# Hybrid decoder trunk on eight cores: the order of x, weight, constant and memory loads at the stage seams

### What does this kernel compute?

```python
# D_MODEL 1024, BATCH 8, SEQ 2048, DEPTH 2, MEM_LEN 256
for l in range(DEPTH):
    h = rmsnorm(x, norm_g[l])
    proj = jnp.einsum('bsd,de->bse', h, w_in[l])
    # split into the inputs of the four branches and the gate logits
    o_sb = stick_breaking_attention(q, k, v) * silu(sb_z)          # 8 heads of 64, blocks of 128
    o_dn = rmsnorm(gated_delta_rule(cq, ck, cv, g_log, beta)) * silu(dn_z)   # after conv(4)+silu
    o_rt = head_groupnorm(retention_chunkwise(rope(q), rope(k), v)) * silu(rt_z)
    o_mem = memory_cross_attention(mem_q, mem, mem_norm_g[l], w_mem_kv[l])
    merged = sum(gates[:, :, i] * (o_i @ w_br_i[l]) for i in range(4))
    x = x + merged @ w_out[l]
return rmsnorm(x, final_norm_g)
```

### What was edited?

In the first norm, x goes to four homes, two of them new (the space of `obT` and of part of `mT`), each load in two halves with a semaphore for each; the first x tile is issued ahead of the constants. Gains and the matmul constants follow the first x tile; the other constants follow all x tiles (unit `small`). VectorE's wait for `c_m` moves from `init` to its own unit `small`, and the positions' sines and cosines come on VectorE after the norm of tile 1. In the merge stages the homes are 0, 1, 2, 0, the load of tile 0 and each output-weight load are held back by some merge steps, and the last store of each final tile goes in four parts. The memory tokens are loaded first thing in the woven stage; rotary's tables are loaded after ScalarE's turn for them. The planner's guess for the rotary swap goes from 2.8 to 5.5 us, and the rank of the fill lanes is changed by a factor 0.93.

```diff
-CV = 12
+CV = 11
...
-    def x_load(src, tc):
-        slot = P.count["x_i"] % 2
-        P.t("x_i")
-        u = P.unit("x_ld", src=src, tc=tc, slot=slot, st=P.x_free.get(slot), saved=P.x_saved.get(tc) if src else None)
-        u["ld"] = (f"x_ld{slot}", P.t(f"x_ld{slot}", 16))
+    def x_load(src, tc, slot, parts=1, us=14.0):
+        u = P.unit("x_ld", src=src, tc=tc, slot=slot, parts=parts, st=P.x_free.get(slot), saved=P.x_saved.get(tc) if src else None)
+        u["ld"] = [(f"x_ld{slot}{'ab'[j]}", P.t(f"x_ld{slot}{'ab'[j]}", 16)) for j in range(parts)]
...
-        P.at[u["ld"]] = P.clk["pe"] + 14.0
+        for j in range(parts):
+            P.at[u["ld"][j]] = P.clk["pe"] + us + 5.0 * j
...
             if N["save"]:
-                w = P.unit("x_st", l=N["l"] - 1, tc=tc, slot=s, after=[N["x"][tc, 7]] if N["l"] < DEPTH else [v["t"]])
+                if N["l"] < DEPTH:
+                    w = P.unit("x_st", l=N["l"] - 1, tc=tc, slot=s, ks=[(0, 8, N["x"][tc, 7])])
+                else:
+                    w = P.unit("x_st", l=N["l"] - 1, tc=tc, slot=s, ks=[(k, k + 2, ts[k + 1]) for k in range(0, 8, 2)])
...
+        while 1 not in N["ap"]:
+            yield lambda: 1 in N["ap"]
         yield ("dve", [], 0)
         v = P.unit("trig", ld=u["ld"], v=[("tr", P.t("tr")) for _ in range(11)])
-        P.est("dve", 7.5, [], v["v"][10])
+        P.est("dve", 6.5, [], v["v"][10])
...
             for tc in range(NT):
-                while tc >= 2 and tc - 2 not in N["ap"]:
-                    yield lambda: tc - 2 in N["ap"]
-                v = x_load(0, tc)
+                v = x_load(0, tc, tc, 2, 8.0 + 10.0 * tc)
                 N["slot"][tc] = v["slot"]
                 for k in range(8):
-                    N["x"][tc, k] = v["ld"]
+                    N["x"][tc, k] = v["ld"][k // 4]
+                if tc == 0:
+                    P.unit("gains")
                 yield ("pe", [], 0)
-
-        weave(P, [load_lane(), square_lane(N), rsqrt_lane(N), trig_lane()])
+            P.unit("small")
+
+        weave(P, [load_lane(), square_lane(N), rsqrt_lane(N), trig_lane(N)])
...
+        X["mem_ld"] = u = P.unit("mem_ld", l=l)
+        u["ld"] = ("mem_ld", P.t("mem_ld", 16))
...
-            return k - 100 if made / total < len(X["w"]) / 160 / 1.0 else k
+            return k - 100 if made / total < len(X["w"]) / 160 / 0.93 else k
...
-                P.at[u["sw"]] = P.at[u["t"]] + 2.8
+                P.at[u["sw"]] = P.at[u["t"]] + 5.5
...
-        u = P.unit("mem_ld", l=l)
-        u["ld"] = ("mem_ld", P.t("mem_ld", 16))
+        u = X["mem_ld"]
+        P.at[u["ld"]] = P.clk["act"] + 12.0
+        yield ("act", [u["ld"]], 0)
         P.unit("rt_ld", l=l, trig=P.trig, ld=P.t("rt_ld", 160))
-        yield ("act", [], 0)
         s = P.unit("mm_sq", ld=u["ld"])
...
         for ec in range(8):
-            while M.get("dc", -1) < ec:
-                yield lambda: M.get("dc", -1) >= ec
+            while M.get("dc", -1) < min(ec + 1, 7):
+                yield lambda: M.get("dc", -1) >= min(ec + 1, 7)
...
         for tc in range(NT):
-            if tc == 1:
+            slot = (0, 1, 2, 0)[tc]
+            if tc == 0:
+                while M.get("dc", -1) < 6:
+                    yield lambda: M.get("dc", -1) >= 6
+            else:
                 while not M.get("mm_over"):
                     yield lambda: M.get("mm_over")
-                P.x_free[1] = [*(P.x_free.get(1) or []), M["last"][2]]
-            while tc >= 2 and (tc - 2 not in N["ap"]):
-                yield lambda: tc - 2 in N["ap"]
-            v = x_load(M["l"], tc)
-            M["x", tc] = v["ld"]
+            if tc in (1, 2):
+                P.x_free[slot] = [*(P.x_free.get(slot) or []), M["last"][tc]]
+            if tc == 3:
+                while 0 not in N["ap"]:
+                    yield lambda: 0 in N["ap"]
+            v = x_load(M["l"], tc, slot)
...
-        xt[1] = oRT[:, :, :].rearrange("p a b -> p (a b)").bitcast(F32).rearrange("p (k t) -> p k t", k=8)
+        for t in (obT[:, :, :], oRT[:, :, :], mT[:, 0:4, :]):
+            xt.append(t.rearrange("p a b -> p (a b)").bitcast(F32).rearrange("p (k t) -> p k t", k=8))
...
@@ vector_program: init @@
-                dve.wait_ge(SE("c_m"), 112)
-                dve.tensor_copy(out=maskb[:, :], in_=dnc[:, 640:704]).then_inc(SE("c_cv"), 1)
...
+            def small(u):
+                dve.wait_ge(SE("c_m"), 112)
+                dve.tensor_copy(out=maskb[:, :], in_=dnc[:, 640:704])
+                for l in range(DEPTH):
+                    dve.tensor_scalar(out=bgh[:, l, :], in0=bgate[:, l, :], scalar1=0.5, scalar2=None, op0=ALU.mult).then_inc(SE("c_bg"), 1)
```

More of the change, by code:

```diff
@@ L307, in rsqrt_lane @@
             P.est("act", 1.32, [p["mm"], u["free"]], u["rs"], "exp")
+            ts = []
             for k in range(8):
@@ L311, in rsqrt_lane @@
                 v["t"] = ("n_ap", P.t("n_ap"))
+                ts.append(v["t"])
                 P.est("dve", 0.8, [u["rs"]], v["t"])
@@ L316, in rsqrt_lane @@
             if N["save"]:
-                w = P.unit("x_st", l=N["l"] - 1, tc=tc, slot=s, after=[N["x"][tc, 7]] if N["l"] < DEPTH else [v["t"]])
-                w["st"] = (f"x_st{s}", P.t(f"x_st{s}", 16))
+                if N["l"] < DEPTH:
+                    w = P.unit("x_st", l=N["l"] - 1, tc=tc, slot=s, ks=[(0, 8, N["x"][tc, 7])])
+                else:
+                    w = P.unit("x_st", l=N["l"] - 1, tc=tc, slot=s, ks=[(k, k + 2, ts[k + 1]) for k in range(0, 8, 2)])
+                w["st"] = (f"x_st{s}", P.t(f"x_st{s}", 16 * len(w["ks"])))
                 P.x_free[s].append(w["st"])
@@ L323, in norms, with trig_lane @@
         return dict(l=l, save=save, x={}, slot={}, p={}, mm={}, ap={}, n=0)
-    def trig_lane():
+    def trig_lane(N):
         u = P.unit("trig_ld", ld=("tr_ld", P.t("tr_ld", 16)))
+        while 1 not in N["ap"]:
+            yield lambda: 1 in N["ap"]
         yield ("dve", [], 0)
         v = P.unit("trig", ld=u["ld"], v=[("tr", P.t("tr")) for _ in range(11)])
-        P.est("dve", 7.5, [], v["v"][10])
+        P.est("dve", 6.5, [], v["v"][10])
         yield ("act", [v["v"][10]], 0, "silu")
@@ L1065, in m_lane @@
         l = X["l"]
-        u = P.unit("mem_ld", l=l)
-        u["ld"] = ("mem_ld", P.t("mem_ld", 16))
+        u = X["mem_ld"]
+        P.at[u["ld"]] = P.clk["act"] + 12.0
+        yield ("act", [u["ld"]], 0)
         P.unit("rt_ld", l=l, trig=P.trig, ld=P.t("rt_ld", 160))
-        yield ("act", [], 0)
         s = P.unit("mm_sq", ld=u["ld"])
         s["t"] = sa()
-        P.est("act", 1.9, [], s["t"])
+        P.est("act", 1.9, [u["ld"]], s["t"])
         yield ("pe", [s["t"]], 1)
@@ L1418, in x_lane @@
         for tc in range(NT):
-            if tc == 1:
+            slot = (0, 1, 2, 0)[tc]
[3 more added lines that the diff above has]
+            else:
                 while not M.get("mm_over"):
                     yield lambda: M.get("mm_over")
-                P.x_free[1] = [*(P.x_free.get(1) or []), M["last"][2]]
-            while tc >= 2 and (tc - 2 not in N["ap"]):
-                yield lambda: tc - 2 in N["ap"]
-            v = x_load(M["l"], tc)
-            M["x", tc] = v["ld"]
+            if tc in (1, 2):
[4 more added lines that the diff above has]
+            v = x_load(M["l"], tc, slot)
+            M["x", tc] = v["ld"][0]
             N["slot"][tc] = v["slot"]
@@ L1450, in xo_lane @@
                 P.est("dve", 0.78, [p["mm"], u["x"]], u["t"])
-    P.unit("init", ld=P.t("c_ld", 16 * 6), cv=P.t("c_cv", 12))
+    P.unit("init", ld=P.t("c_ld", 16 * 6), cv=P.t("c_cv", 11))
     first_norm()
@@ L1584, in build @@
             with ExitStack() as ph:
-                xt = [sb("xt0", [128, 8, TC], F32, ph), None]
+                xt = [sb("xt0", [128, 8, TC], F32, ph)]
                 wout = sb("wout", [128, 8, 8, 128], BF16, ph)
@@ L1671, in sync_program, with gains @@
         def sync_program(sp):
-            def init(u):
+            def small(u):
+                sp.dma_start(out=bgate[:, :, :], in_=bgate_d[:, :, :]).then_inc(SE("c_m"), 16)
+                sp.dma_start(out=rtsd[:, :], in_=rtsd_d[:, :]).then_inc(SE("c_m"), 16)
+                sp.dma_start(out=rtrp[:, :], in_=rtrp_d[:, :]).then_inc(SE("c_m"), 16)
+                sp.dma_start(out=retg[:, :, :], in_=retg_d[:, :, :]).then_inc(SE("c_m"), 16)
+                sp.dma_start(out=dng[:, :], in_=dng_d[:, :]).then_inc(SE("c_m"), 16)
+                sp.dma_start(out=dncw[:, :, :, :], in_=dncw_d[:, :, :, :]).then_inc(SE("c_m"), 16)
+                sp.dma_start(out=dnc[:, :], in_=dnc_d[:, :]).then_inc(SE("c_m"), 16)
+            def gains(u):
                 sp.dma_start(out=cstf, in_=cst_d[:, :, :]).then_inc(SE("c_ld"), 16)
@@ L1676, in init @@
                 sp.dma_start(out=fing[:, :], in_=fing_d[:, :]).then_inc(SE("c_g"), 16)
[L1677 to L1683, removed]
             def all_engines(u):
@@ L1691, in x_ld @@
                 after(sp, u["saved"])
```

(29 more changed lines are left out.)

### What did one profiled run look like?

One profiled execution on the slowest core, in us unless ns is written; L12 is line 12 of the kernel. 1 busy time (PEld: TensorE's weight loads), 2 busy tenths in 40 slices (PEclk: granted clock), 3 DMA queues, 4 the chain that ended last, 5 costly groups with the idle time before them and its releaser, 6 DMA issues.

```text
span 2811.9 us, 56639 instructions; the slowest of 8 cores (2787.2 to 2811.9 us)
## 1 busy us (share of the span) xinstructions
PE 2426.3 (86%) x18704; PEld 1148.7 (41%) x18704; DVE 1663.1 (59%) x2647; ACT 1729.9 (62%) x2589; POOL 495.0 (18%) x773
## 2 busy tenths in 40 slices
PE   2888889899899976999988889889888988599996
PEld 0344444444354422444433444444334443144442
DVE  3779983366445443555568898725654454255555
ACT  3657764587688896333346667538777889733322
POOL 1435432000000000111025344300000000011100
PEclk8889999999899997999989899999999999799998
DMA  5633312411322104443366231151222121154415
GB/s 149 101 51 53 50 23 69 80 37 39 66 43 50 43 32 98 75 78 74 103 166 101 39 55 31 36 113 24 59 45 55 37 52 40 40 109 87 83 47 180
DMA packets 121165, 190.68 MB, mean 68 GB/s; under 512 B 16448, under 2 KB 43328, under 8 KB 120896
## 3 DMA queue, kind: packets, MB, share of 16 engines
q0 software_dynamic: 51504, 80.40, 19.6%
q1 hardware_dynamic: 69392, 106.67, 12.2%
HBM read 216.02 MB, written 42.34 MB: 92 GB/s over the span
## 4 chain that ended last, share of the span: by engine, by line
PE 55%; DVE 14%; issue 10%; ACT 9%; DMA 8%; SPq 2%; POOL 1%; DVEq 1%; ACTq 0%; POOLq 0%
PE ps L2661 12%; PE ps L2651 12%; PE ps L2856 7%; PE ps L2673 4%; DVE s_dacc L2115 3%; PE ps L2694 2%; PE ps L2703 2%; PE ps L2681 2%; PE ps L2865 2%; PE ps L2712 2%; DMA s_rtw<-s_rtk 2%; ACT s_wv L1977 2%; PE ps L2463 2%; ACT s_ez L1963 2%; SPq L1727 1%
## 5 line engine op out<-in xcount | busy, mean ns | idle before, releaser
L2661 PE MATMUL ps<-s_hT,s_wb 128*128 128x512 bf16 x1920 | 512.5, 394 | 33.9 <-DVE s_rscm L2354 14.1
L2651 PE MATMUL ps<-s_hT,s_wb 128*128 128x512 bf16 x1536 | 362.8, 379 | 0.7 <-DVE s_macc L2403 0.7
L1963 ACT ACTIVATE s_ez<-ps 128x1024 f32<-128x1024 f32 (+2 forms) x320 | 286.0, 894 | 116.8 <-PE ps L2685 57.0
L1977 ACT ACTIVATE s_wv<-ps 128x1024 bf16<-128x1024 f32 (+2 forms) x320 | 284.0, 893 | 72.6 <-PE ps L2694 69.4
L2054 ACT ACTIVATE s_sg<-ps,s_bgh 128x512 f32<-128x512 f32 x192 | 129.4, 684 | 302.8 <-PE ps L2651 302.8
L1751 POOL DMA_DIRECT2D s_wb<-w_in x252 | 138.1, 549 | 957.7 <-PE ps L2651 258.4
L2266 DVE TENSOR_TENSOR s_run<-s_run,s_spb 128x1024 bf16<-128x1024 bf16 (+3 forms) x288 | 174.1, 605 | 222.3 <-ACT s_spb L1970 163.5
L1970 ACT ACTIVATE s_spb<-s_ez 128x1024 bf16<-128x1024 f32 (+2 forms) x320 | 298.0, 931 | 5.3
L2661 PEld LDWEIGHTS ps<-s_hT,s_wb 128*128 128x128 bf16 x1920 | 173.8, 100 | 246.7 <-issue 90.5
L2463 PE MATMUL ps<-s_hT,s_wb 128*128 128x512 bf16 x1024 | 250.5, 398 | 23.6 <-DMA s_wb<-w_in 10.3
L2115 DVE SCALAR_TENSOR_TENSOR s_dacc<-s_dxin,s_dncw,s_dacc 128x512 f32<-128x512 f32 x288 | 238.7, 840 | 25.8 <-ACT s_dacc L1875 13.8
(11 more groups left out here) (261 smaller groups left out, 3788.4 us busy)
## 6 DMA issues: line engine op xcount, KB each, us to landing
s_wb<-w_in POOLq DMA_DIRECT2D x252, 256.0 KB, 4.5
gs<-s_gst SPq DMA_DIRECT2D x64, 256.0 KB, 2.6
s_kg<-gs SPq DMA_DIRECT2D x64, 256.0 KB, 6.5
s_xt<-xT SPq DMA_DIRECT2D x4, 2048.0 KB, 12.3
s_oRT<-xT SPq DMA_DIRECT2D x4, 2048.0 KB, 9.7
zs<-s_zst SPq DMA_DIRECT2D x64, 128.0 KB, 1.9
s_zst<-zs SPq DMA_DIRECT2D x64, 128.0 KB, 2.5
s_rtw<-s_rtk SPq DMA_DIRECT2D x128, 64.0 KB, 2.0
```

Source lines behind the costliest of these rows:

```text
L1963: act.activation(out=ez[s][:, :, c0:], in_=pst[:, 2 * s:2 * s + 2, c0:], func=AF.Exp)._wait_ge(*S_(u["z"])).then_inc(SE("sb_e"), 1)
L1977: act.activation(out=wv[s][:, :, c0:], in_=pst[:, 2 * s:2 * s + 2, c0:], func=AF.Exp)._wait_ge(*S_(u["tri"])).then_inc(SE("sb_w"), 1)
L2651: i = pe.matmul(ps[b][:, :], lhsT=wb(w)[:, k, :], rhs=hT[:, k, tsl(u)], start=(k == 0), stop=(k == 7))
L2661: i = pe.matmul(ps[b][:, :], lhsT=wb(w)[:, k, :], rhs=hT[:, k, tsl(u)], start=(k == 0), stop=(k == 7))
```

### How long did it take before?

| | |
|---|---|
| median of 3 runs | 2816.18 us |
| the profiled execution, its own time | 2813.46 us |
| its span, slowest core (core 2) | 2811.9 us |
| spans of the eight cores | 2787.2 to 2811.9 us |
| granted TensorE clock, mean by core | 0.937 to 0.941 |
| first norm ends, VectorE enters the barrier | 72.8 us |
| layer 2's norm ends, VectorE enters the barrier | 1439.2 us |
| last store issued | 2804.7 us |

### What happened to the run time?

Change in run time: -3.0%.

The changed kernel took 2725.75, 2730.16 and 2731.51 us; the ratio to the kernel before is 0.9696 (95% interval 0.9674 to 0.9718), about 85 us of 2815 won.

What follows compares the result with a forecast made beforehand. TensorE (86% busy) was taken to bound most of the kernel, the change acting at the seams. Start +6, end -10, layer seam -3, memory tokens -8 and woven stage -5 sum to -20, so 2796 us, range 2773 to 2816.

Steps and rivals of the forecast that it cites:

- The new guess for the swap and the earlier fill reorder the woven stage: Woven stage: the planner's new swap guess and earlier fill change the order; 5 us won, give or take 15.
- The start: First norm: VectorE waits for c_m behind all of x, so the norm ends near 79 instead of 72.8; 6 us lost.
- The end: Last stretch: tile 3's x arrives early, TensorE runs on, the last quarter's store is shorter; 10 us won.
- The seam between the layers: Between the layers: only 8.5 us of TensorE work was left after 1422; about 3 us won.
- The memory tokens: ScalarE's idle wait during their load: TensorE regains at most 5 us in each layer, 8 together.

Runs made afterwards that it cites:

- the earlier fill alone: The kernel before with only the rank factor of the fill lanes changed from 1.0 to 0.93; 2819.11 us, ratio 1.0009.

### Why was the prediction wrong?

**The outcome and its main cause.** The time fell by 3.0% (ratio 0.9696, 0.9674 to 0.9718); 2796 us was forecast, 0.7% less, and nothing under 2773. The largest single cause is one number of the planner, its guess for the time that the rotary swap takes, raised from 2.8 to 5.5 us: alone it took the kernel to 2778.58 us (ratio 0.9863, 38 us). With the output-weight loads and the merge's first load of x held back as well, the kernel took 2752 to 2759 us (ratio 0.9791, 59 us). The mechanism is one of order: VectorE works its list in order, and with the old guess it stood still at the reader of the swapped rows, 83.9 us in all on core 7.

**The step that failed: "The new guess for the swap and the earlier fill reorder the woven stage; I estimate 5 us won, give or take 15".** The term was not worked out from rows. The trace before had its size: VectorE waited 83.9 us on core 7 (78.3 on core 2) for the swap, up to 5.2 us at a time, and the real time from the writer of the swapped rows to their reader was 3.9 to 6.8 us, 4.2 in the median of 32, where the planner held 2.8. With the new guess alone it puts 4.0 instructions in between in place of 2.4 and the waits fall to 20.0 us on core 7; with the whole change they fall to 12.6 us, and the two woven stages are 43 us shorter. With the earlier fill alone the time did not move (ratio 1.0009, 0.9995 to 1.0023). The page before also lists the swap with 2% of the chain that ended last, some 56 us of 2812, beside 1% for its issue line.

**The missing term: the start of the merge.** The forecast sum has nothing for the output-weight loads, which the change holds back by one merge step each. The gap between the last log-sum matmul of the woven stage and the first gate matmul fell from 22.1 and 21.1 us to 10.0 and 10.0 on core 7, 23 us in both layers (20 in the mean of the cores). Before, the branch weights stood behind an output-weight load that may not be issued ahead of the barrier, and TensorE stood still 13.3 us for them in the first layer. Holding the output weights back alone cut the gap to 9 us but won nothing that can be told from zero (ratio 0.9984, 0.9963 to 1.0005), because the merge then grew from 259 to 267 us, waiting for gate rows beside 2 MB of x. With the merge's load of x held back to its step 6 as well, the merge was 259.0 us again, and the mean span of the six cores that were granted the full clock in the first merge was 2779.5 us in place of 2803.0, 23 us less.

**The start: right.** A loss of 6 us was forecast, from the wait for the small constants that the planner puts ahead of the first norm's multiplies, behind all of x. The chain after has just that: the last of x lands at 43.3 us and the last constant at 44.6 (47 forecast), four tiles follow one another on VectorE, and the norm ends at 77.1 us in place of 72.8 (79 forecast). By the chains, this wait takes back what four homes for x win, the wait of 9.5 us for tile 3; no run changed the start alone.

**The end: right.** 10 us were forecast from TensorE running on through tile 3 and from the store in quarters; the last stretch fell by 10.9 us on core 7, from 84.7 to 73.8, and TensorE was busy without a break until its last matmuls. The seam between the layers: 3 us forecast, 2.2 measured. Both are read from the traces; no run changed them alone.

**The memory tokens: too high.** 8 us were forecast from loading the memory tokens ahead of rotary's tables. Alone, this gave a ratio of 0.9986 (0.9971 to 1.0002), though ScalarE's waits for the tokens did shrink by 9 us over both layers. In the kernel after it still waits 30.2 us for them where it waited 39.7 (core 7): moved ahead in the order, the load is still issued only behind the barrier, at 491.9 us.

**What stays open.** The new guess with the output weights and x held back accounts for 59 of the 85 us by a run. By the mean span of the eight cores it is 60 of 78 us, and the other 18 are split by the traces alone: 13 in the gaps (16 us each without the rest of the change, 9 to 10 with it), 12 in the last stretch and 2 between the layers, less 5 at the start and 3 in the woven stages. The rank factor 0.93, which brings retention's work forward, is the likely cause of the shorter gaps; alone it changed nothing, and with the new guess it was run only as part of the whole change. The some 4 us less in the delta-rule stages on core 7 were not looked into: among the kernels those stages vary by more (425.4 to 438.5 us on core 7).

### What carries over to other kernels?

When instruction streams are ordered by a planner, its time for a round trip (a write, a DMA, a read) is worth checking against the trace: a guess that is too short leaves the in-order engine standing, with all that is queued behind. Here 2.8 us were planned for what took 3.9 to 6.8, VectorE stood still 84 us over 32 swaps, and a guess of 5.5 took 38 us off the kernel. Before a change is costed, list the waits of the engine whose order it changes, even where that engine is not the busiest one. And at a barrier look for the load that may not cross it and for what is queued behind it; once that is mended, another transfer in the same stretch can take the gain back, as the load of x did here.

### What was not expected of the hardware?

Issuing a load can itself take long. In the kernel after, SyncE issues the eight half loads of x (1 MB each) one behind the other, with four small loads after the first pair. The first pair took 0.97 us to issue, but the second 4.42, the third (`s_oRT`) 15.35 and the fourth 5.38 us; no run shows what held them (SyncE's issues: start us, us):

```profile
1.07 0.97 SPq L1712 DMA_DIRECT2D s_xt<-xT  x2
...
4.52 4.42 SPq L1712 DMA_DIRECT2D s_obT<-xT  x2
8.98 15.35 SPq L1712 DMA_DIRECT2D s_oRT<-xT  x2
24.37 5.38 SPq L1712 DMA_DIRECT2D s_mT<-xT  x2
...
38.55 0.60 SPq L1695 DMA_DIRECT2D s_dnc<-c_dn  x1
```

So the last of the constants behind them was issued only at 38.6 us. And one of the four 64 KB pieces of a swap lands 2.0 us after its issue (median). The Trainium skill (DMA: Bandwidth & Descriptors, "Anatomy of one DMA — SWDGE (gpsimd) path") has about 2.0 us as the fixed part of a DMA on GpSimd's path; these are issued by SyncE, and the trace shows the same size. Yet four of them, issued one after another at 0.57 us each behind a semaphore, make the round trip from VectorE's write to its read 3.9 us at the least and 4.2 in the median.
